# One alternation of expert rows between TensorE and VectorE, run through the stages without a restart

**Profile.** The page is one execution under the profiler, slowest core; times in us unless marked ns, Lnnn a source line. Parts: engine busy times, 40 slices in busy tenths (PEclk is TensorE's granted clock), DMA queues, the critical chain, the costliest instruction groups (busy, mean ns, idle before and its releaser), DMA issues. The chain is left out here.

```text
span 2091.9 us, 20132 instructions
## 1 busy us (share of the span) xinstructions
PE 1651.6 (79%) x6315; PEld 1013.4 (48%) x6315; DVE 1248.6 (60%) x2894; ACT 619.4 (30%) x1695; POOL 641.2 (31%) x526
## 2 busy tenths in 40 slices
PE   7978856898588987769589879867777657877777
PEld 6668734677245554657245557523333223333333
DVE  4246744126699646898575367986666445555554
ACT  2122232112265424242458423322323211111111
POOL 0000000002133324343234234433444254555451
PEclk9959985599699998989799999988999979999998
DMA  4200000135799978586689899889999799999997
GB/s 161 85 1 1 1 31 0 68 128 223 304 371 391 389 291 332 216 323 227 224 302 342 306 361 406 342 343 419 422 421 417 320 413 420 420 421 421 420 420 295
DMA packets 88212, 596.31 MB, mean 285 GB/s; under 512 B 11268, under 2 KB 14468, under 8 KB 16952
## 3 DMA queue, kind: packets, MB, share of 16 engines
q0 software_dynamic: 73728, 536.90, 63.8%
q1 hardware_dynamic: 13240, 57.46, 7.5%
q10 hardware_dynamic: 1152, 0.81, 0.1%
HBM read 593.04 MB, written 2.10 MB: 284 GB/s over the span
## 5 line engine op out<-in xcount | busy, mean ns | idle before, releaser
L202 POOL DMA_INDIRECT ring<-in_expert_uv,idx x352 | 441.4, 1254 | 1208.7 <-DVE gates L1443 501.8
L293 PE MATMUL acc<-ring,diag 128*128 128x512 f32 x1208 | 584.3, 631 | 116.3 <-ACT diag L276 109.6
L245 DVE CUSTOM_DVE_ANT_0 ring<-ring,y 128x1024 f32<-128x1024 f32 x352 | 419.6, 1222 | 108.6 <-DMA ring<-in_expert_uv,idx 106.8
L293 PEld LDWEIGHTS acc<-ring,diag 128*128 128x128 f32 x1208 | 233.9, 202 | 409.8 <-issue 407.0
L1699 PE MATMUL acc<-big_ring,big_diag 128*128 128x512 f32 x640 | 315.4, 651 | 99.2 <-ACT big_diag L1686 99.0
L1663 DVE CUSTOM_DVE_ANT_0 big_ring<-big_ring,y 128x1024 f32<-128x1024 f32 x160 | 195.9, 1226 | 187.2 <-DMA big_ring<-in_expert_uv,stage 187.2
L1699 PEld LDWEIGHTS acc<-big_ring,big_diag 128*128 128x128 f32 x640 | 129.6, 208 | 284.9 <-issue 153.6
L1644 POOL DMA_INDIRECT big_ring<-in_expert_uv,stage x160 | 195.0, 1219 | 178.7 <-PE acc L1699 148.6
L267 ACT ACTIVATE acts<-dots 128x2 f32<-128x2 f32 x176 | 35.6, 202 | 394.2 <-DVE dots L245 290.9
L1497 PE MATMUL key_banks<-xnT,w_blocks 128*128 128x256 f32 x512 | 117.6, 384 | 1.6 <-DVE xnT L1542 1.6
L1682 ACT ACTIVATE big_acts<-big_dots 128x4 f32<-128x4 f32 x40 | 8.2, 206 | 338.8 <-DVE big_dots L1663 338.8
(11 more groups left out here) (310 smaller groups left out, 1933.7 us busy)
## 6 DMA issues: line engine op xcount, KB each, us to landing
w_blocks<-in_w_in SPq DMA_DIRECT2D x18, 1024.0 KB, 8.4
w_blocks<-in_w_pq SPq DMA_DIRECT2D x16, 1024.0 KB, 4.9
w_blocks<-in_w_out SPq DMA_DIRECT2D x8, 1024.0 KB, 7.5
ring<-in_expert_uv,idx POOLq DMA_INDIRECT x352, 9.4
big_ring<-in_expert_uv,stage POOLq DMA_INDIRECT x160, 27.4
h<-in_x SPq DMA_DIRECT2D x4, 512.0 KB, 6.2
keysT<-in_keysT SPq DMA_DIRECT2D x2, 1024.0 KB, 4.7
out<-h SPq DMA_DIRECT2D x4, 512.0 KB, 3.1
```

The source lines that it names most:

```text
L202: pool.indirect_dma_start(self.ring[:, k, :], None, self.uv, row).then_inc(self.full[k], 16)
L245: dve.tensor_tensor_reduce(out=self.ring[:, k, 0:D], in0=self.ring[:, k, 0:D], in1=self.xn[:, tt, :], scale=1.0, scalar=0.0, op0=ALU.mult, ...
L293: mm = pe.matmul(self.acc[:, a * 512:(a + 1) * 512], self.diag[:, m % DRING, :], self.ring[:, k, D + a * 512:D + (a + 1) * 512], start=ins ...
```

**Timings so far.**

| | before |
|---|---|
| median of 3 runs | 2087.43 us (2084.03 to 2093.73) |
| the profiled execution | 2093.73 us, span 2091.9 us |
| TensorE matmul busy | 1651.6 us (79%) |
| VectorE busy | 1248.6 us (60%) |
| ScalarE busy | 619.4 us (30%) |
| GpSimd busy | 641.2 us (31%) |
| DMA | 596.31 MB, mean 285 GB/s |
| rows summed on VectorE | 50 of 352 |

**Task.**

```python
def block(args):
    xb, eb, gb = args
    h = jnp.einsum('ped,pd->pe', expert_u[eb], xb)
    return jnp.einsum('pe,ped->pd', jax.nn.gelu(h, approximate=False) * gb, expert_v[eb])
...
h = h + jnp.concatenate([y_gdn, y_mla], axis=-1) @ w_out[l]
h = h + peer(rms_norm(h, ffn_norm[l]), w_pq[l], sub_keys[l], expert_u[l], expert_v[l])
```

**Change tried.** Before, each stage has an alternation of its own, pair by pair from its first row: in the delta rule, in the output projection and in the first three fifths of score_and_choose every second pair goes to VectorE; in the attention no row does. After, one alternation runs from the first row of the delta rule to three fifths of score_and_choose, the attention included, and doesn't start anew at a stage. By the counts in `SHARE` VectorE sums 30 rows of the delta rule, 22 of the attention, 8 of the output projection and 12 of score_and_choose: 72 instead of 50. In the last two stages it is now the even pairs (counted from the stage's start) that go to VectorE, and before it was the odd ones. The order of beats, the ring and the gathers stay as they are.

```diff
--- before.py
+++ after.py
@@ -163,10 +163,10 @@
         self.total, self.granted, self.over = total, 0, {1: [0], 2: [0, 0]}
 
         self.summed, self.due, self.sums = whole.sem("summed"), [0, 0], 0
-        self.by_dve = []
-        for k, n in SHARE.items():
-            end = {"delta_rule": n, "out_project": n, "score_and_choose": n * 3 // 5}.get(k, 0)
-            self.by_dve += [m < end and m // PAIR % 2 == 1 for m in range(n)]
+        first = SHARE["score_own"] + SHARE["project"]
+        last = first + SHARE["delta_rule"] + SHARE["attention"] + SHARE["out_project"]
+        last += SHARE["score_and_choose"] * 3 // 5
+        self.by_dve = [first <= i < last and (i - first) // PAIR % 2 == 1 for i in range(total)]
         self.dve_upto = [sum(self.by_dve[:i]) for i in range(total + 1)]
         self.pe_upto = [i - n for i, n in enumerate(self.dve_upto)]
```

**Forecast.** The prediction took TensorE to bound the attention's units before, with the DMA queues as the floor after. Units -15, preparation +5 and output projection -3 gave -13 us: 2075 us, between 2064 and 2087.

**Outcome.** The edit cost 0.63% of the run time.

| | before | after |
|---|---|---|
| median | 2090.3 us (10 runs) | 2102.8 us (10 runs) |
| ratio of the medians | | 1.0063, 95% interval 1.0048 to 1.0079 |
| profiled execution | 2093.73 us, span 2091.9 us | 2099.84 us, span 2098.0 us |
| TensorE matmul busy | 1651.6 us | 1632.6 us |
| VectorE busy | 1248.6 us | 1274.9 us |

A forecast was written before the change was run, and what follows sets the result against it.

The forecast's parts named there:

- The units, forecast at -15 us: Attention's 16 units: about 16 rows (30 us) move from TensorE to VectorE, giving 86 to 88 us instead of 102.
- the hand-overs: Attention's 16 units: alternating engines pass work to each other, so 86 to 88 us are expected above the 78 us floor.
- the floor: Attention's 16 units: the DMA queues' 32.6 MB take at least 78 us at 420 GB/s.
- The preparation, forecast at +5 us: Attention before the units: the chain runs on VectorE and four sums land there, +5 us.
- The output projection, forecast at -3 us: Output projection, 1176 to 1236: TensorE loses one more pair, 3.8 us, of which 3 count.
- The prediction's strongest way to the other side: Units tied by ScalarE's and VectorE's order, preparation's sums all count, clock 0.91: about 2094 us; no chance of its own.

**Why the prediction was wrong.**

The forecast was 13 us faster, 2075 us in a range of 2064 to 2087; measured were 2102.8 us, 12.5 us slower than 2090.3 us. The main cause is TensorE's granted clock in the attention's 16 units. Two rows of every second unit went to VectorE, TensorE was then idle for short times there, its granted clock fell from 1.00 to between 0.51 and 0.75 in seven of sixteen stretches of 6 us, and the rows and products that it still has to do take up to twice as long: 3.75 us for a row instead of 1.9 us. With the changed kernel left as it is and TensorE only given products with zeros to do in place of the rows that it had lost, the clock stayed at 1.00, the time was 2090.62 us, ratio 1.0010 to the kernel before (0.9998 to 1.0023), and the 15 periods between the masks (VectorE's step on the scores, once a unit) took 83.0 us instead of 93.1 us. At full clock, then, the change is worth nothing by the medians: the units gain 4.9 us up to the projection, about what four more sums in the preparation cost (5.5 us). The Trainium skill, "TensorE: Matmul & The Clock Gate", Part 1, says that "the default state is throttled, and activity releases the throttle"; the traces agree in the direction, with 1.00 where TensorE was busy 99.5 of 102 us before, 0.82 where it was busy 87.0 of 102 us after, and 1.00 again with the products of zeros.

- **The units, forecast at -15 us: this step failed.** They took 5.2 us more between the first and the last mask (93.1 against 87.9 us) and 1.7 us more behind it. The step took the largest sum of busy time over the whole stretch (77 us for VectorE, 75 to 76 for ScalarE, 78 for the DMA) and added 8 to 10 us for the hand-overs. It missed two things. First, it took 30 us of rows off TensorE and reckoned with no change of its clock, since the profile before showed 1.00; that 1.00 was granted to an engine busy throughout, and the change took just that away. This is worth 11.8 us, the difference that the products with zeros made: 10.1 us between the masks and 1.7 us behind them. Second, the rows go over in pairs: one unit has two sums and no row of TensorE, the next has two rows and no sum. VectorE needs 5.90 us in the first, TensorE sets the length of the second, 7.27 us at the low clock, where the forecast made 5.4 to 5.5 us a unit. Even at full clock (5.90 and 5.47 us) the 15 periods took 83.0 us, and with what follows them 95.9 us against 100.8 us before, 4.9 us less where 15 were forecast. With the same 22 rows spread one by one, each unit had one of each, the 15 periods took 74.1 us, 13.8 us less than before (10.9 us with what follows them), and the kernel 2084.24 us, ratio 0.9970 (0.9958 to 0.9981). The busy times added up to a bound that an even spread nearly reaches; they were no forecast for the change as made.
- **Where the units' own bound is.** In the evenly spread kernel ScalarE waited for nobody in units of 4.98 to 5.2 us, half of which is two table loads of 1.28 us each. The Trainium skill, "ScalarE: Activation LUTs", What ACT_TABLE_LOAD costs, gives about 1283 ns for a load and about 1380 ns of drain for a switch to another set. The trace agrees on the load; of the drain it shows nothing: the Exp starts at 1106.28, 1.29 us after its load (1104.99), and the next load at 1106.99, 0.02 us after the last step of the Exp (1106.78, 0.19 us). The measurement decides here. The sum of busy times had counted the loads, but only as part of ScalarE's total. The DMA queues, at a share of 1.01 and 423 GB/s in a window of 24 us, were full as well: their 78 us had been forecast as the floor, so they lie close behind ScalarE.
- **The preparation, forecast at +5 us for four sums on VectorE's chain: right.** From VectorE's second `cT` copy near the start of the preparation to the first mask it went from 45.8 to 51.3 us. Three profiled kernels with these sums have 51.3 us, three without them 44.3 to 45.8 us. With the preparation's rows left on TensorE it was 45.4 us, and the kernel took 2098.76 us, ratio 1.0033 instead of 1.0063.
- **The output projection, forecast at -3 us: right in direction, mis-sized, and mostly given back.** Its stretch went from 55.1 to 48.1 us, two pairs of rows less, at 3.6 us each. The forecast had counted one. One pair is gone to VectorE; the other only slid behind the last block of the projection's matmuls, into the scoring, which took 122.2 instead of 116.4 us. The slide is that in this stage and the scoring the even pairs go to VectorE, and before it was the odd ones. With the slide alone the kernel was level, 2091.22 us, ratio 1.0008 (0.9996 to 1.0021). The two stages together gave 1.2 us in these profiles. This line of TensorE in the changed kernel shows the slid pair, the last one, behind the last of the projection's blocks:

```profile
1189.55 9.08 PE L1291 MATMUL h_banks<-w_blocks,yT 128*128 128x256 f32 x32 [4.99 <-DMA w_blocks<-in_w_out]
1198.47 3.60 PE L293 MATMUL acc<-ring,diag 128*128 128x512 f32 x8
...
1229.49 3.60 PE L293 MATMUL acc<-ring,diag 128*128 128x512 f32 x8
```

- **The prediction's strongest way to the other side** named both causes, units tied by the order of work and a lower clock, and priced them at 2094 us. The mechanism was right and the price too low: it took the 0.91 of the next stage as the clock, where the units had 0.82 on average and half speed where several of TensorE's rows stood. Its 2094 us were still within 0.5% of the kernel before; to what came, slower by over 0.5%, the prediction had given a chance of 0.08.

Units at full clock can be read in the changed kernel too: between 1116 and 1140 us the clock was 1.00, and VectorE's masks there are

```profile
1126.78 0.30 DVE L1147 TENSOR_TENSOR mla_banks<-mla_banks,k_mask 128x128 f32<-128x128 f32 x1 [1.33 <-PE mla_banks L1223]
...
1132.82 0.29 DVE L1147 TENSOR_TENSOR mla_banks<-mla_banks,k_mask 128x128 f32<-128x128 f32 x1
...
1138.86 0.30 DVE L1147 TENSOR_TENSOR mla_banks<-mla_banks,k_mask 128x128 f32<-128x128 f32 x1 [2.47 <-PE mla_banks L1223]
```

Both periods are 6.04 us, the first tied by VectorE's two sums (no idle time ahead of the second mask), the second by TensorE's two rows (2.47 us of idle time ahead of the third), against 6.4 us for the same units before: so here the change gave a third of a microsecond each, where 0.9 was forecast.

What stays open: with only the attention's rows moved, and no slide, the kernel took 2107.74 us, ratio 1.0093 (1.0078 to 1.0108), more than the full change, although the slide by itself is worth nothing. The profiles don't show where these 5 us lie; they vary by as much ahead of the attention. Why the scoring stage is longer by more than the slid pair (5.8 against 3.6 us) is not settled either. It goes with the slide: the two kernels without it have 116.4 and 116.6 us, the five with it 118.0 to 122.3 us. In the changed kernel VectorE waits 15.9 us for gathers between 1230 and 1350, and 4.4 us before, but in the others this wait and the length don't go together (9.6 us of waits in a stage of 122.3 us, 14.4 in one of 118.6), so the waits alone don't explain it.

**What to carry to other kernels.**

A granted clock of 1.00 in the profile before a change holds for the work that TensorE had then. Whoever takes work from TensorE without making it leave the path should reckon its remaining work at half speed as one of the outcomes, and can test that by giving it idle products to do, as was done here (93.1 against 83.0 us). When a stage hands over between engines every few microseconds, move work in pieces as small as one such step, and compare the engines' sums step by step; the average over the stage is a bound and no forecast.

**What was not expected of the hardware.**

No idle time of TensorE between 1076 and 1176 us in the changed kernel was longer than 1.8 us, yet the granted clock averaged 0.82 there. The busy share by itself does not tell where it falls. From 1116 to 1140 us TensorE was busy only 19.2 of 24 us and had 1.00, while over all 15 periods it was busy 81.3 of 93.1 us and had 0.82; and that busy time is itself stretched, as a record takes up to twice as long at the lower level. Nor does the idle time just ahead of a row tell it: the row at 1094.28 us took 3.75 us after 0.69 us of idle time, and this one came after more of it and ran at full clock:

```profile
1120.86 1.95 PE L293 MATMUL acc<-ring,diag 128*128 128x512 f32 x4 [1.65 <-ACT diag L276]
```

In the 15 periods of the evenly spread kernel TensorE was busy 66.5 of 74.1 us and had 0.98, and with the products of zeros 77.5 of 83.0 us and 1.00. What these traces show is that each of the two fillings of TensorE's idle time went with a clock near 1.00; which property of the work decides it stays open.
